# A third token block's u dots by gathered rows instead of by matmuls, with six row buffers, 80 candidate pairs and a new spread of the dots

## The chip, the cores and the metric

The kernel runs on one core of a Trainium2 chip. The metric is device time in microseconds of one execution, the median of several runs of the same program. Everything is float32; large products go through float32r matmuls on a high and a low part of each operand.

## The reference, cut to what matters

The layer works on 1024 tokens of width 1024: a projection, retention and sliding-window attention, an output projection with a layer norm (this gives `h`), and then the PEER feed-forward, which is where the change lies:

```python
q = (xt @ w_pq).reshape(T, H, 2, PEER_HALF)                 # H = 8 heads
s = jnp.einsum('thpd,hpkd->thpk', q, sub_keys)              # 128 keys on each of 2 sides
s1, i1 = lax.top_k(s[:, :, 0], K)                           # K = 16
s2, i2 = lax.top_k(s[:, :, 1], K)
cand = (s1[..., :, None] + s2[..., None, :]).reshape(T, H, K * K)
top_s, pos = lax.top_k(cand, K)                             # 16 of the 256 pairs
g = jax.nn.softmax(top_s, axis=-1)
u = jnp.take(u_tab, ib, axis=0)                             # 128 experts a token (8 heads x 16)
a = jax.nn.gelu(jnp.einsum('cd,ced->ce', xb, u), approximate=False) * gb
y = jnp.einsum('ce,ced->cd', a, jnp.take(v_tab, ib, axis=0))
```

`u_tab` and `v_tab` have 16384 rows (128 x 128 experts) of 1024 numbers. Both inputs of a pair sum are sorted, since a top-k gives them in falling order.

## The kernel before, in words

The 1024 tokens are 8 blocks of 128 (`TB`). The program runs five stages one after the other: `project`, `attend`, `score` (queries, key scores, and most of the top-k of blocks 0 and 1), `experts_in` (everything with `u`), `experts_out` (everything with `v`).

A block can meet the experts in two ways. **By matmuls**: TensorE multiplies all 16384 experts with the block's tokens, and a dense table of gates, zero except at the chosen experts, picks. **By rows**: GpSimd gathers, for one of the 128 choices at a time, each token's own row of `u` (an indirect DMA of 128 rows of 4 KB, 512 KB), and VectorE takes the dot product of each row with the token's `h` (`dot`, L1276 to L1286). `UB = 2` blocks go by rows in `u`, `GB = 2` blocks by rows in `v`; the other six go by matmuls in both.

**experts_in** is written out by hand as a schedule. It has 8 turns (`s`), one for 16 expert tiles each, and a turn has 32 slots (`k`), two for a tile. In an even slot TensorE does the tile's first product (`z_first`, 8 slices x 3 matmuls, 512 columns), in an odd one the rest (`z_rest`, 24 matmuls of 256 columns), L1093 to L1107. ScalarE splits off the high part of each `u` tile (L795) and takes z out of PSUM (L1175); GpSimd subtracts for the low part (`lo`, L799); SyncE loads the tiles two ahead, each when the low part before it in the same buffer is done (L1063). Every engine goes through the same slots in the same order:

- VectorE in slot `k` of turn `s`: one-hot tables for the gates (`make_hot`, L1269, in turns 2 to 7, 32 in a turn, built against a copy of iota in PSUM), one piece of the top-k of block `s + 2` (`top_piece`, turns 0 to 5: per quarter turn of 8 slots, `side` twice and `pairs` for each of two heads, then `names` in the seventh), then this slot's dots (`own_rows`).
- TensorE in slot `k`: the z product, then the gate matmuls of the tables of the slot before (`gates`, L1109: they need ScalarE's scaled copy of the table, L1141, and `make_hot` waits for the matmuls of two tables before). At slot 0 of turns 2 to 7 it transposes the next block's choices (L1122 to L1130) and for that waits for `found_in`, which VectorE raises at the end of a block's top-k.
- GpSimd in slot `k`: the low part of the next tile (even slots), then the gathers of this slot's dots, `EARLY = 2` ahead; a gather waits until the dot that last used its buffer is done (`row_used`, L1214). The ring has `RING = 3` buffers.
- `PER_TURN = [24, 34, 27, 27, 27, 27, 45, 45]` says how many of the 256 dots fall into each turn.

Before the first turn VectorE finishes the last head of blocks 0 and 1 and raises `picked_in`, without which no row of them can be gathered (L1297 to L1306). `top16` (L725) is max, find, replace, max, find, on 128 scores for a side and on 256 sums for the pairs. `names` (L750) splits each position into its two ranks (a shift and a mask), compares them with 16 places (L758), multiplies by the key numbers (L762) and sums (L764). Six gate blocks (tokens of blocks 2 to 7) go out to memory as `gates`, z of the same six as `z`.

In the last turn SyncE loads the first z, gates and v of the next stage (L1070 to L1087), ScalarE takes their Gelu and VectorE multiplies by the gates (`first_product`).

**experts_out** runs 32 rounds of 4 experts' groups; TensorE's matmuls (L1443 to L1445) follow one another, ScalarE takes the Gelu of z, VectorE multiplies it by the gates (`product`), splits and adds; the rows of blocks 0 and 1 of `v` go through a ring of 4.

The memory plan matters: one region, `room` (class `Ahead`), is carved twice, once for top-k scratch (`TopK.__init__`, L711 to L716) and once for the next stage's first inputs.

## Time and profile before

| | us |
|---|---|
| median of 3 runs (3078.38 to 3083.45) | 3078.61 |
| the profiled execution: its time | 3082.5 |
| its span, first to last instruction | 3080.7 |
| experts_in, from the first z matmul to the next stage | 741.7 to about 2001 |
| PE busy | 2980.4 (97%) |
| DVE busy | 2327.8 (76%) |
| ACT busy | 1204.8 (39%) |
| POOL busy | 1053.0 (34%) |

So 1.8 us lie outside the span. The profile's busy time of PE is modelled, since matmuls overlap: it says that PE had something in flight, and not that it was at its peak. "DMA share" is the mean busy share of the 16 DMA engines. PE is TensorE, PEld its weight loads, DVE is VectorE, ACT ScalarE, POOL GpSimd, SP SyncE.

### The profile page before, as it was taken

The numbers are of one execution on the slowest core, as the hardware profiler recorded it, in microseconds if no ns is written. First come the engines' busy times: TensorE is split into PE (matmuls) and PEld (weight loads), VectorE is DVE, ScalarE is ACT, GpSimd is POOL, SyncE is SP. The second block draws the span as 40 slices with busy tenths as digits, with TensorE's granted clock in tenths as the row PEclk, the third lists the DMA queues.
The fourth block names the chain that finished last, engine by engine and source line by source line (L and its number), as shares of the span: only waits on it lengthen the run. The fifth ranks groups of instructions, "written<-read, shape, count | busy, mean of one in ns | idle before, by whom it ended". The sixth has DMA issues, their size and how long they took to land. (4 is left out here: it accounts for less than half of the span.)

```text
span 3080.7 us, 42384 instructions
## 1 busy us (share of the span) xinstructions
PE 2980.4 (97%) x15866; PEld 2565.9 (83%) x15866; DVE 2327.8 (76%) x4289; ACT 1204.8 (39%) x2245; POOL 1053.0 (34%) x750
## 2 busy tenths in 40 slices
PE   7997998999999999999999999979999999999998
PEld 6887886888888899989898999868888888888887
DVE  4214775567988888888887556569998998999898
ACT  2112332222222566656566657533333333333331
POOL 3222221001455443443434454424433333333331
PEclk9997998999999999999999999989999999999999
DMA  4223222222677666666666888789988898888881
GB/s 169 84 89 123 104 97 83 72 79 69 236 247 255 228 225 234 223 246 241 240 231 250 288 299 301 290 297 317 321 299 302 283 313 292 295 307 296 298 306 74
DMA packets 291846, 693.46 MB, mean 225 GB/s; under 512 B 20304, under 2 KB 134352, under 8 KB 288464
## 3 DMA queue, kind: packets, MB, share of 16 engines
q1 hardware_dynamic: 189776, 315.61, 30.7%
q0 software_dynamic: 73728, 268.47, 24.4%
q10 hardware_dynamic: 28160, 106.96, 9.0%
q8 instruction: 113, 1.85, 0.2%
q14 instruction: 69, 0.57, 0.1%
HBM read 564.08 MB, written 126.88 MB: 224 GB/s over the span
## 5 line engine op out<-in xcount | busy, mean ns | idle before, releaser
L1443 PE MATMUL y_ps<-v_hi,a_hi 128*128 128x512 f32 x1536 | 600.1, 391 | 20.4 <-DVE y L1572 11.5
L1444 PE MATMUL y_ps<-v_lo,a_hi 128*128 128x512 f32 x1536 | 599.6, 390 | 0.0
L1445 PE MATMUL y_ps<-v_hi,a_lo 128*128 128x512 f32 x1536 | 599.4, 390 | 0.0
L799 POOL TENSOR_TENSOR u_lo<-u_raw,u_hi 128x1024 fp32r<-128x1024 f32 x128 | 314.6, 2458 | 725.0 <-ACT u_hi L795 724.0
L1104 PE MATMUL z_first<-hT_hi,u_hi 128*128 128x512 f32 x1024 | 409.9, 400 | 9.5 <-PEq L825 5.1
L1508 POOL DMA_INDIRECT v_rows<-in_v,room x192 | 259.7, 1353 | 463.1 <-DVE y L1555 439.2
L1106 PE MATMUL z_first<-hT_hi,u_lo 128*128 128x512 f32 x1024 | 401.3, 392 | 0.0
L1105 PE MATMUL z_first<-hT_lo,u_hi 128*128 128x512 f32 x1024 | 400.7, 391 | 0.0
L1443 PEld LDWEIGHTS y_ps<-v_hi,a_hi 128*128 128x128 f32 x1536 | 289.6, 189 | 81.6 <-issue 11.9
L1445 PEld LDWEIGHTS y_ps<-v_hi,a_lo 128*128 128x128 f32 x1536 | 289.6, 189 | 60.4
L1444 PEld LDWEIGHTS y_ps<-v_lo,a_hi 128*128 128x128 f32 x1536 | 289.6, 189 | 60.3
L1273 DVE TENSOR_TENSOR hot<-near,iT 128x1024 f32<-128x1024 f32 x192 | 234.1, 1222 | 124.2 <-PE g_ps L1114 122.2
L1572 DVE TENSOR_TENSOR y<-y_ps,y 128x512 f32<-128x512 f32 x384 | 255.2, 685 | 80.9 <-PE y_ps L1445 77.6
L1104 PE MATMUL z_rest<-hT_hi,u_hi 128*128 128x256 f32 x1024 | 297.0, 290 | 0.0
L1105 PE MATMUL z_rest<-hT_lo,u_hi 128*128 128x256 f32 x1024 | 289.7, 283 | 0.0
L1106 PE MATMUL z_rest<-hT_hi,u_lo 128*128 128x256 f32 x1024 | 289.6, 283 | 0.0
L1146 ACT ACTIVATE hot_g<-hot,gT 128x128 f32<-128x128 f32 x768 | 244.4, 390 | 77.7 <-DVE hot L1273 50.0
L1285 DVE CUSTOM_DVE_ANT_0 u_rows<-u_rows,h_ps 128x1024 f32<-128x1024 f32 x170 | 207.3, 1219 | 73.7 <-DMA u_rows<-in_u,room 62.0
L1555 DVE SCALAR_TENSOR_TENSOR y<-v_rows,a_rows,y 128x1024 f32<-128x1024 f32 x192 | 242.5, 1278 | 1.7 <-DMA v_rows<-in_v,room 1.7
L1475 ACT ACTIVATE v_hi<-room 128x1024 fp32r<-128x1024 f32 x128 | 135.4, 1058 | 271.7 <-DMA room<-in_v 267.9
L1104 PEld LDWEIGHTS z_first<-hT_hi,u_hi 128*128 128x128 f32 x1024 | 193.7, 189 | 46.4 <-issue 5.2
L1106 PEld LDWEIGHTS z_first<-hT_hi,u_lo 128*128 128x128 f32 x1024 | 193.3, 189 | 42.5
(195 smaller groups left out, 5829.4 us busy)
## 6 DMA issues: line engine op xcount, KB each, us to landing
u_raw<-in_uT SPq DMA_DIRECT2D x128, 512.0 KB
room<-in_v SPq DMA_DIRECT2D x128, 512.0 KB
z<-z_sb ACTq DMA_DIRECT2D x128, 384.0 KB
gates<-g_sb ACTq DMA_DIRECT2D x24, 2048.0 KB
room<-z SPq DMA_DIRECT2D x16, 1536.0 KB
z_in<-z SPq DMA_DIRECT2D x16, 1536.0 KB
g_in<-gates SPq DMA_DIRECT2D x16, 1536.0 KB
room<-gates SPq DMA_DIRECT2D x15, 1536.0 KB
```

The lines of the kernel that those rows point to most:

```text
L799: self.nc.gpsimd.tensor_tensor(self.u_lo[e][:], self.u_raw[e][:], self.u_hi[e][:].bitcast(F32), ALU.subtract).then_inc(self.u_lo_in[e], 1)
L1104: nc.tensor.matmul(o, u_hi[e][:, k], hT_hi[:, k, cols], start=(k == 0), stop=False)
L1105: nc.tensor.matmul(o, u_hi[e][:, k], hT_lo[:, k, cols], start=False, stop=False)
L1106: last = nc.tensor.matmul(o, u_lo[e][:, k], hT_hi[:, k, cols], start=False, stop=(k == KT - 1))
L1146: last = nc.scalar.activation(hot1_g[g][:, t], hot[g][:, 0, t], ACT.Copy, scale=gT[:, t0 + t:t0 + t + 1])
L1273: nc.vector.tensor_tensor(hot[g][:], bc(bc(iota_ps, 1, 4), 1, 2), bc(iT[:, :, t0:t0 + 4], 3, NK), ALU.is_equal).then_inc(hot_in[g], 1)
L1443: nc.tensor.matmul(o, ah, v_hi[p][:, i, c], start=(i == 0), stop=False)
L1444: nc.tensor.matmul(o, ah, v_lo[p][:, i, c], start=False, stop=False)
L1445: last = nc.tensor.matmul(o, al, v_hi[p][:, i, c], start=False, stop=(i == GROUP - 1))
L1508: nc.gpsimd.indirect_dma_start(out=rows_in[i % RING][:], out_offset=None, in_=d["v"].rearrange("a b c -> (a b) c"), in_offset=bass.Indirec ...
L1555: nc.vector.scalar_tensor_tensor(y[:, b], rows_in[i % RING][:], a_rows[:, b, slot:slot + 1], y[:, b], ALU.mult, ALU.add).then_inc(added[b], 1)
L1572: nc.vector.tensor_tensor(y[:, GB + s, c], y_ps[n % 8][:], y[:, GB + s, c], ALU.add).then_inc(y_read, 1)
```

## The change

Three blocks go by rows in `u` (`UB = 3`), two in `v` as before. So z is computed for 640 tokens: `z_first` has 384 columns and not 512. There are 384 dots and 384 gathers of `u` rows. Block 2's dots are turned into activations in turn 6 (a Gelu and a product, code that was there behind `if UB > GB`), and the gate matmuls spread them as they spread the gates of the other blocks: block 2 is the last of the six, in turn 7, with `kept` in the place of its gates. The gate blocks now come in the order 3, 4, 5, 6, 7, 2, so that at turn `s` the block whose top-k ended in turn `s - 1` is transposed; before, one turn lay between. The next stage takes block 2's values directly, without Gelu and product. The pairs are cut to 80: `top_piece` sums rank 0 and 1 with 16 ranks, 2 and 3 with 8, 4 to 7 with 4, 8 to 15 with 2, in four instructions, and a new `decode` gets the two ranks back. `names` loses its two small instructions and comes twice in every second quarter turn, in its seventh and eighth slot. The ring has six buffers, five ahead, two of them the v buffers of the next stage, whose loads now wait for the last dot.

```diff
-UB = 2
+UB = 3
...
+    KEPT = [(0, 2, 16), (2, 2, 8), (4, 4, 4), (8, 8, 2)]
...
     def pairs(self, link, b, h):
-        link(nc.vector.tensor_tensor(self.cand[:], bc(self.top[:, 0], 2, TOPK), bc(self.top[:, 1], 1, TOPK), ALU.add))
-        self.top16(link, self.cand[:].rearrange("p a b -> p (a b)"), self.cand_left[:],
-                   self.best[:, b % 2, h], self.pos[:, b % 2, h])
+        at = 0
+        for first, n, wide in self.KEPT:
+            part = self.cand[:, at:at + n * wide].rearrange("p (a c) -> p a c", c=wide)
+            last = nc.vector.tensor_tensor(part, bc(self.top[:, 0, first:first + n], 2, wide),
+                                           bc(self.top[:, 1, 0:wide], 1, n), ALU.add)
+            at += n * wide
+        link(last)
+        self.top16(link, self.cand[:], self.cand_left[:], self.best[:, b % 2, h], self.pos[:, b % 2, h])
+    def decode(self, link, b, half):
+        pos = self.pos[:, b % 2, half * PH // 2:(half + 1) * PH // 2]
+        row, col = self.ab[:, 0], self.ab[:, 1]
+        link(nc.vector.tensor_scalar(self.step, pos, 4, None, ALU.logical_shift_right))
+        link(nc.vector.tensor_scalar(self.step, self.step, 1, None, ALU.max))
+        nc.vector.tensor_scalar(self.past, self.step, 16, -16, ALU.mult, ALU.add)
+        link(nc.vector.tensor_scalar(self.step, self.step, -1, 5, ALU.mult, ALU.add))
+        link(nc.vector.tensor_tensor(col, pos, self.past, ALU.subtract))
+        link(nc.vector.tensor_tensor(row, col, self.step, ALU.logical_shift_right))
+        link(nc.vector.tensor_tensor(self.past, row, self.step, ALU.logical_shift_left))
+        link(nc.vector.tensor_tensor(col, col, self.past, ALU.subtract))
     def names(self, link, b, two):
-        nc.vector.tensor_scalar(self.ab[:, 0], pos, 4, None, ALU.logical_shift_right)
-        link(nc.vector.tensor_scalar(self.ab[:, 1], pos, 15, None, ALU.bitwise_and))
...
-    RING, EARLY = 3, 2
+    RING, EARLY = 6, 5
-    PER_TURN = [24, 34, 27, 27, 27, 27, 45, 45]
+    PER_TURN = [50, 60, 38, 38, 38, 38, 84, 38]
...
-            first = 6 if s == 0 else 0
-            before, n = sum(PER_TURN[:s]), SLOTS - first
+            first, end = 6 if s == 0 else 0, SLOTS // 2 if s == TB - 1 else SLOTS
+            n = end - first
...
                     if n == 0:
                         sp.wait_ge(found_in, TB - 2)
+                        sp.wait_ge(h_taken, UB)
...
                     elif n == 2:
+                        sp.wait_ge(row_used, UB * PH * TOPK)
                         for e in range(2):
                             sp.dma_start(ahead.v_raw[e][:], d["v"][e]).then_inc(ahead.v_here[e], 16)
...
-                    elif n == 6:
-                        tk.names(link, b, q)
-                    elif n == 7 and q == Q - 1:
-                        v.wait_ge(exps, b + 1)
-                        tk.gates(link, b)
+                    elif n == 6 and q % 2:
+                        tk.decode(link, b, q // 2)
+                        tk.names(link, b, q - 1)
+                    elif n == 7 and q % 2:
+                        tk.names(link, b, q)
+                        if q == Q - 1:
+                            v.wait_ge(exps, b + 1)
+                            tk.gates(link, b)
...
                 for b in range(2):
-                    tk.names(link, b, PH // 2 - 1)
+                    tk.decode(link, b, 1)
+                    for two in range(Q // 2, Q):
+                        tk.names(link, b, two)
```

## Rows read from the trace of the kernel before

**Rows 1.** Windows, one turn of experts_in each (turns 0, 2, 6, 7).

```profile
core 0: us, PE busy (x) PEld busy (x) DVE busy (x) ACT busy (x) POOL busy (x), PEclk, DMA share, GB/s
741.70:877.50 135.80, 132.93 (x734) 116.67 (x735) 120.42 (x344) 31.77 (x48) 60.96 (x40) 0.97 0.62 216
...
1013.40:1176.50 163.10, 163.10 (x1031) 147.27 (x1030) 138.99 (x316) 98.81 (x207) 67.75 (x45) 1.00 0.64 229
...
1665.70:1828.70 163.00, 163.00 (x1029) 147.06 (x1029) 95.37 (x130) 101.33 (x209) 79.83 (x60) 1.00 0.79 284
1828.70:2001.00 172.30, 167.24 (x1049) 150.20 (x1048) 97.02 (x134) 107.92 (x220) 78.63 (x60) 1.00 0.84 304
```

**Rows 2.** Waits of VectorE in turns 2 to 5 (first row), in turn 6 (second).

```profile
DVE hot L1273 <- PE g_ps L1114: 69.9, 36, 3.6
...
DVE u_rows L1285 <- DMA u_rows<-in_u,room: 28.2, 14, 3.3
```

**Rows 3.** Windows, the last stage (experts_out).

```profile
2001.00:3080.70 1079.70, 1050.61 (x4608) 868.41 (x4608) 958.35 (x1199) 342.75 (x507) 360.42 (x265) 0.99 0.83 285
```

**Rows 4.** Timeline of TensorE: start, duration; 24 z_rest matmuls, then 24 z_first.

```profile
1004.93 0.28 PE L1104 MATMUL z_rest<-hT_hi,u_hi 128*128 128x256 f32 x1
...
1007.80 0.40 PE L1104 MATMUL z_first<-hT_hi,u_hi 128*128 128x512 f32 x1
...
1013.27 0.28 PE L1104 MATMUL z_rest<-hT_hi,u_hi 128*128 128x256 f32 x1
```

**Rows 5.** Timeline of VectorE: the end of the top-k in turns 1 and 5.

```profile
1016.12 0.29 DVE L775 TENSOR_TENSOR found<-gap_e,gap_r 128x128 f32<-128x128 f32 x1
...
1670.54 0.29 DVE L775 TENSOR_TENSOR found<-gap_e,gap_r 128x128 f32<-128x128 f32 x1
```

**Rows 6.** Timeline of VectorE: sides, pairs and names in turn 0, dots in turn 6.

```profile
741.82 0.28 DVE L728 MAX8 top<-room 128x8 f32<-128x128 f32 x1
...
745.22 0.43 DVE L741 TENSOR_TENSOR room<-top 128x256 f32<-128x256 f32 x1
...
748.05 0.29 DVE L748 TENSOR_TENSOR gap<-best 128x128 f32<-128x128 f32 x1
...
784.53 1.23 DVE L758 TENSOR_TENSOR room<-ab,places 128x1024 f32<-128x1024 uint32 x1
...
788.38 1.23 DVE L1283 COPY h_ps<-h_own 128x1024 f32<-128x1024 f32 x1
...
1691.04 1.21 DVE L1285 CUSTOM_DVE_ANT_0 room<-room,h_ps 128x1024 f32<-128x1024 f32 x1
...
1692.40 1.22 DVE L1285 CUSTOM_DVE_ANT_0 u_rows<-u_rows,h_ps 128x1024 f32<-128x1024 f32 x1
```

**Rows 7.** Groups by form, whole span: line, engine, shapes, count, busy us, mean ns, idle.

```profile
L762 DVE TENSOR_TENSOR room<-room,top_i 128x512 f32<-128x512 f32 x64 | 70.9, 1148 | 1.1
...
L731 DVE MAX8 top<-room 128x8 f32<-128x128 f32 x128 | 37.8, 295 | 4.4
...
L741 DVE TENSOR_TENSOR room<-top 128x256 f32<-128x256 f32 x64 | 43.9, 686 | 0.6
...
L731 DVE MAX8 best<-room 128x8 f32<-128x256 f32 x64 | 27.4, 428 | 2.2
```

**Rows 8.** DMA queues in turn 6 (1665.7 to 1828.7).

```profile
q0 software_dynamic: 6337, 23.08, 40.3%
q10 hardware_dynamic: 2880, 14.68, 22.7%
q1 hardware_dynamic: 2305, 8.39, 15.3%
```

**Rows 9.** Windows: the fullest stretches of the DMA engines, and a cold TensorE.

```profile
1828.70:1853.00 24.30, 24.30 (x154) 21.85 (x154) 12.77 (x20) 13.11 (x29) 11.38 (x9) 1.00 0.97 363
2008.00:2033.00 25.00, 22.06 (x92) 17.75 (x90) 4.69 (x7) 3.58 (x5) 0.92 (x1) 0.95 1.05 372
...
280.00:300.00 20.00, 11.65 (x66) 10.34 (x63) 12.95 (x29) 12.97 (x28) 10.55 (x7) 0.67 0.59 205
```

More of the change, by code:

```diff
@@ L717, in __init__ @@
         self.top = sb("top", [P, 2, TOPK])
[L718 removed]
+        self.ab = sb("ab", [P, 2, PH // 2, TOPK], U32)
+        self.step, self.past = (sb(n, [P, PH // 2, TOPK], U32)[:] for n in ("step", "past"))
         self.top_i = sb("top_i", [P, 2, 2, PH, TOPK], U32)
@@ L945, in search @@
                     tk.pairs(link, b, h)
-                    if h % 2:
-                        tk.names(link, b, h // 2)
+                    if h % 4 == 3:
+                        tk.decode(link, b, h // 4)
+                        for two in range(2):
+                            tk.names(link, b, h // 4 * 2 + two)
                 def turn(h):
@@ L996, in experts_in @@
         g_sb = [sb(f"g_sb{b}", [P, NK, GT]) for b in range(2)]
-        rows_in = ahead.rows + [sb(f"u_rows{i}", [P, D]) for i in range(RING - len(ahead.rows))]
-        h_own = sb("h_own", [P, D])
-        kept = sb("kept", [P, 3, PH * TOPK])
+        rows_in = ahead.rows + ahead.v_raw
+        rows_in = rows_in + [sb(f"u_rows{i}", [P, D]) for i in range(RING - len(rows_in))]
+        h_own = tiles.h_own
+        kept = sb("kept", [P, 3, PH * TOPK]) if UB > GB else None
         z_first, z_rest = [bank(f"z_first{e}") for e in range(2)], bank("z_rest")
@@ L1025, in own_rows @@
         def own_rows(s, k):
-            first = 6 if s == 0 else 0
-            before, n = sum(PER_TURN[:s]), SLOTS - first
-            return range(before + PER_TURN[s] * max(k - first, 0) // n, before + PER_TURN[s] * max(k + 1 - first, 0) // n)
+            first, end = 6 if s == 0 else 0, SLOTS // 2 if s == TB - 1 else SLOTS
+            n = end - first
+            at = [sum(PER_TURN[:s]) + PER_TURN[s] * min(max(j - first, 0), n) // n for j in (k, k + 1)]
+            return range(at[0], at[1])
         def steps_at(s, k):
@@ L1622, in build @@
             tk = TopK(nc, inner, ahead)
-            tiles = ExpertTiles(nc, inner)
+            tiles = ExpertTiles(nc, inner, ahead)
             score(nc, d, hT_hi, hT_lo, tk, tiles, ahead)
```

15 lines of the change are left out of this document (9 added, 6 removed).

## The prediction

> **What bounds the kernel now.** I read the windows by turn first [rows 1], then the waits of VectorE [rows 2], then the steps on each engine. A turn of experts_in with gates lasts 163.1 us and TensorE is in flight all of it; VectorE is busy for 139 us of it, and in turns 2 to 5 it stands 69.9 us waiting for gate matmuls to give back a table buffer [rows 2]. So TensorE sets the pace and VectorE has some 17.5 us of room a turn. In turn 6, with 45 dots and no top-k, VectorE is busy for only 95 us, yet the DMA engines are at 0.79 and 28.2 us go to waiting for gathered rows (those of one buffer are not in that row) [rows 1, 2]. The last stage is TensorE's: 1050.6 of 1079.7 us in flight [rows 3]. The question is therefore what becomes the bound when TensorE's share shrinks: VectorE and the DMA engines both get more work.
>
> **TensorE.** 24 matmuls of 256 columns take 1007.80 - 1004.93 = 2.87 us, 24 of 512 take 1013.27 - 1007.80 = 5.47 us [rows 4]: 0.120 and 0.228 us each, 0.108 for 256 columns. With 384 columns I take the middle, 0.174; the bounds are 0.120 and 0.228 (a gain below nothing is excluded: nothing is added to the instruction). A turn has 16 x 24 of them, so it loses 384 x 0.054 = 20.7 us. What TensorE asks for is then 384 x (0.174 + 0.120) = 112.9 us in turns 0 and 1, and 163.1 - 20.7 = 142.4 in turns 2 to 7, 9.2 more at the end of the last (172.3 - 163.1, the hand-over, unchanged). Were nothing else in the way, 8 x 20.7 = 166 us would go.
>
> **VectorE's units** [rows 6, 7]. A side costs (745.22 - 741.82)/2 = 1.70 us. The pairs cost 748.05 - 745.22 = 2.83, of which five searches run over 256 sums: a max takes 428 ns over 256 and 295 over 128, 1.04 ns an element, so 176 elements fewer save 0.183. I give all five the same and get 0.91. The one sum of 0.43 becomes four of 16 or 32 elements; no row shows such small sums, bounds 0.3 and 0.9 in all, I take 0.45, as before. Names, from the compare on, cost 788.38 - 784.53 = 3.85 when nothing disturbs them. But the sum L741 has a mean of 0.686 against 0.43 in that stretch, and a multiply L762 1.148 against some 0.67: operations that read two SBUF tensors are now and then held up while GpSimd works. So pairs are 1.92 + 0.26 = 2.18 and names 3.85 + 2 x 0.48 = 4.8. Decode is eight small instructions, seven of them awaited: bounds 0.8 and 4 us, I take 0.25 each, so 1.9, and 0.6 for being held up once in four times. Dots: two in a row start 1.36 us apart, one followed by something else costs 1.14 [rows 6]; I take 1.28 where slots hold two or three and 1.17 for each of those added in turns 2 to 5.
>
> The Trainium skill (SBUF — State Buffer, section "SBUF: two separate sides") says that an operation with two SBUF inputs and a GpSimd operation exclude each other for a whole instruction. The trace agrees: the excess on L741 is there and the dots, whose `h` lies in PSUM, have none. It speaks against the change: each decode puts in five such operations. If each waited as long as a mean L741 does, a turn would be 2 x 5 x 0.26 - 1.2 = 1.4 us longer than in my sum.
>
> **Turns 0 and 1.** VectorE's prologue was 28.2 us. It gets a decode and a second names for each of two blocks, loses the two small instructions (0.6) and has cheaper pairs: 28.2 + 2 x (2.5 + 3.85 - 0.6 - 0.91) = 37.9. Top-k of a turn: 16 x 1.70 + 8 x 2.18 + 4 x 4.8 + 2 x 2.5 + 1.5 = 70.3. Turn 0 has 50 dots and a copy of h: 37.9 + 70.3 + 50 x 1.28 + 1.3 = 173.5. Turn 1: 70.3 + 60 x 1.28 + 0.9 = 148.0. That is far over TensorE's 112.9. TensorE can't run ahead: GpSimd issues each gather behind the dot that frees its buffer, and the next low part of `u` stands behind it on GpSimd's queue, so TensorE leads by three slots at most. VectorE ends turn 1 at 741.6 + 321.5 = 1063.1; before, the top-k of turn 1 ended at 1016.4 [rows 5]. **+46.7 us.**
>
> **Turns 2 to 5.** Before, 1016.4 to 1670.8, so 163.6 a turn, 17.5 of it waiting for gates: 146.1 of work. Cheaper pairs take 8 x 0.91 = 7.3, two decodes add 5.0, the two small instructions of names fall away (4 x 0.6 = 2.4), 11 dots add 11 x 1.17 and six of them, second in their slot, 0.23 more: 14.3. Sum 146.1 - 7.3 + 2.6 + 14.3 = 155.7, over TensorE's 142.4: VectorE is the bound here too. 4 x (155.7 - 163.6) = **-31.6 us.**
>
> **Turn 6.** VectorE asks for 32 tables x 1.14 + 84 x 1.28 + 6 = 150 us. The DMA engines ask for more. Of 163.1 us, 40.3% x 163.1 = 65.7 went to 23.08 MB of gathers, which at 0.5245 MB are 44, so 1.49 us each; 37.0 to z and gates and 24.9 to `u` tiles [rows 8]. After: 84 x 1.494 = 125.5, z and gates 34.4 (z is a sixth smaller), tiles 24.9, other queues 0.5: 185.3 us of all engines. Their share over 25 us reached 0.97 with gathers and 1.05 without [rows 9]; I take 1.01, 183.5 us against 163.1: **+20.4 us.** The six buffers don't help here; they cover latency, not throughput.
>
> **Turn 7.** Its first half holds all 38 dots: gathers 56.8, tiles 12.5, z 6.6, gates (23 of 32 tables) 15.2, the next stage's z and gates, now read in this half, 7.8 at the tiles' rate: 98.9, by 1.01 is 97.9 us. Its second half is TensorE's, 56.4 for z and 8.4 for gates, and 9.2 of hand-over: 171.9 against 172.3, **-0.4 us.** The v loads' new wait for the last dot stands ahead of the last four `u` tiles on SyncE's queue; the dots end in the slot in which it is reached, so it costs nothing unless VectorE is late, then as much as it is late by.
>
> **At nothing.** experts_out loses a Gelu, a product and a sixth of the z loads a round; TensorE hides them, and 0 is taken, -5 at most at its start. In `score` VectorE's names for two heads move to the prologue, where they are counted. GpSimd in turn 6 has 84 gathers and 16 low parts behind the DMA engines. The granted clock stays high in the turns; in a cold stretch with TensorE 58% busy it was 0.67 [rows 9], which would make turn 0's 112.9 into 168, still under 173.
>
> **Sum.** +46.7 - 31.6 + 20.4 - 0.4 = +35.1. The profiled execution took 3082.5 us, 1.8 of it outside the span: 3117.6. It stood 3.9 above the median, so against the median 3078.6 + 35.1 = **3114 us**, 1.1% slower.
>
> **Rivals.** *The DMA engines give what VectorE asks for* (the other side). Then turn 6 is 150 instead of 183.5 and turn 7 TensorE's 142.4 + 9.2 = 151.6: 3114 - 33.5 - 20.3 = 3060, faster. It decides at 66 MB in 150 us, 440 GB/s. For it: five-microsecond pieces of turn 7 went over 400 GB/s, when stores ran. Against it: the 24 us with gathers gave 363 GB/s [rows 9], and a gather took its 1.49 us at every load. The Trainium skill (DMA: Bandwidth & Descriptors, "Specifications") gives 435 GB/s as the fabric's ceiling and 358 for a core's HBM; by the first this rival would all but hold, and the rows so far bear out the second.
>
> *VectorE is cheaper too*: sums and decode at their lower bounds and dots at 1.14 take 6 us a turn off six turns, with the DMA engines as in the first rival: 3024; with the DMA engines as forecast, 3078, no change.
>
> *The heavy slots are not absorbed.* Decode and two names fall into two neighbouring slots, 16.7 us with their tables and dots where TensorE has 8.9, and the two light slots in the quarter before, 2.3 us each, can't be used ahead since tables wait for gate matmuls two back. What VectorE loses there is at most 4 x 2.1 = 8.4 us a turn, 34 in turns 2 to 5: 3148. Against it: an engine that is behind waits for nobody.
>
> *The narrower matmul is no shorter*, 0.228: turns 2 to 5 go back to 163, 3114 + 30 + 10 = 3154. Nothing in the rows speaks for it.
>
> **Numbers.** Forecast 0.55 (its own range 3090 to 3140), DMA engines give more 0.2, VectorE cheaper with it 0.05 and without it 0.06, heavy slots 0.11, matmul 0.03. 0.2% of the time, 6 us, is about what a measurement of this kernel can tell from no change. Faster 0.27 (the first rival, the second with it, and 0.02 of the second without it), no change 0.08 (the rest of that and what of the forecast's own spread falls there), slower 0.65. The range 3050 to 3150 leaves out the deepest case and some of the slow ends.
>
> **What would show it.** VectorE busy over 92% of turns 0 to 5 with hardly a wait for gates; turn 0 near 173 us, turns 2 to 5 near 156; TensorE waiting for low parts and tables; turn 6 near 184 with a DMA share near 1 and VectorE waiting for rows in spite of six buffers. It is wrong if turn 6 is at 150 with a share over 1.1, or if VectorE still waits for gate matmuls in turns 2 to 5.

## The result and the profile after

The changed kernel takes **3115.86 us** (median of 4 runs, 3107.47 to 3118.32) against 3080.39 for the kernel before on the same chip (4 runs, 3078.38 to 3083.45): a ratio of 1.0106, 95% interval 1.0094 to 1.0118. It is slower by about 35 us. The forecast was 3114 and slower, so its sign, its size and its range held; several of its terms didn't, and they cancelled. The profiled spans are 3112.1 and 3080.7 us, and the comparison by turns below is made between these two. Windows of the changed kernel, one a row: turns 0 to 5 (each to the end of VectorE's top-k), turns 6 and 7 (from TensorE's transposes), the last stage [rows 1, 3]:

```profile
core 0: us, PE busy (x) PEld busy (x) DVE busy (x) ACT busy (x) POOL busy (x), PEclk, DMA share, GB/s
741.30:920.00 178.70, 132.99 (x816) 130.72 (x816) 165.23 (x459) 34.33 (x55) 91.85 (x70) 0.87 0.73 253
920.00:1077.20 157.20, 119.76 (x744) 117.08 (x744) 147.06 (x383) 29.72 (x47) 95.47 (x76) 0.90 0.85 292
1077.20:1234.80 157.60, 145.26 (x1027) 144.21 (x1027) 146.47 (x372) 99.79 (x209) 76.02 (x54) 0.97 0.78 276
1234.80:1394.00 159.20, 147.86 (x1027) 146.80 (x1027) 143.95 (x371) 99.42 (x209) 76.09 (x54) 0.96 0.76 271
1394.00:1550.80 156.80, 145.71 (x1027) 144.65 (x1027) 145.30 (x371) 99.66 (x209) 76.12 (x54) 0.97 0.78 275
1550.80:1708.00 157.20, 145.78 (x1027) 144.72 (x1027) 146.85 (x372) 99.58 (x209) 74.83 (x54) 0.97 0.77 273
1710.70:1877.70 167.00, 152.44 (x1027) 150.46 (x1028) 136.93 (x201) 99.17 (x209) 116.59 (x100) 0.94 0.99 374
1877.70:2039.60 161.90, 145.39 (x1005) 142.65 (x1002) 91.05 (x120) 100.51 (x215) 69.58 (x52) 0.95 0.75 286
2039.60:3112.00 1072.40, 1050.31 (x4608) 868.44 (x4608) 938.20 (x1163) 322.82 (x473) 351.99 (x263) 0.99 0.82 280
```

VectorE is now busy for 90 to 94% of turns 0 to 5 (165.23 of 178.70; 143.95 of 159.20). TensorE's mean granted clock (as a share of full speed) was 0.97 in turn 0 and 1.00 in the turns after it in the kernel before [rows 1] and is 0.87 to 0.97 now: TensorE stands idle at places in a turn. In turn 6 the DMA share is 0.99. Where the 31.4 us between the spans came from (the marks are VectorE's end of the top-k in turns 1 and 5, TensorE's transposes at the start of turn 7, and the first matmul of the last stage; the forecast counted turns 6 and 7 between slightly other marks):

| stretch | forecast | measured |
|---|---|---|
| to VectorE's end of turn 1 | +46.7 | +60.8 (1077.2 for 1016.4) |
| turns 2 to 5 | -31.6 | -23.6 (630.8 for 654.4) |
| turn 6, to the transposes of turn 7 | +20.4 | +3.8 (1708.0 to 1877.7 for 1670.8 to 1836.7) |
| turn 7, to the last stage | -0.4 | -7.1 (to 2039.6 for 2005.8) |
| last stage | 0 | -2.5 (1072.4 for 1074.9) |

The end of the top-k in turns 1 and 5 [rows 5] is now:

```profile
1076.92 0.29 DVE L796 TENSOR_TENSOR found<-gap_e,gap_r 128x128 f32<-128x128 f32 x1
...
1707.71 0.29 DVE L796 TENSOR_TENSOR found<-gap_e,gap_r 128x128 f32<-128x128 f32 x1
```

Waits of TensorE from the end of turn 1 to the transposes of turn 6 (first two rows), and of VectorE in turns 2 to 5 [rows 2]: total us, times, longest.

```profile
PE g_ps L1158 <- DVEq L1366: 37.0, 5, 11.0
PE g_ps L1143 <- ACT g_sb L1186: 19.1, 8, 4.6
...
DVE hot L1305 <- PE g_ps L1143: 21.9, 17, 3.0
```

Both engines wait for each other. L1158 are the transposes at a turn's start and L1366 raises `found_in`: TensorE has done its slots and stands 6.4 to 6.6 us (11.0 before turn 2) until VectorE has finished the last one. In the kernel before, this wait is not in the trace: there a whole turn lay between the end of a block's top-k and its transposes. VectorE in turn still loses 5.5 us a turn to gate matmuls. The timeline of TensorE at the start of turn 3 shows what the stop leaves behind: start, duration, and in brackets the idle time before.

```profile
1237.53 0.90 PE L1158 MATMUL g_ps<-ident,found 128*128 128x128 f32 x3 [6.41 <-DVEq L1366]
...
1238.44 0.41 PE L1134 MATMUL z_rest<-hT_lo,u_hi 128*128 128x256 f32 x1
1238.65 0.41 PE L1135 MATMUL z_rest<-hT_hi,u_lo 128*128 128x256 f32 x1
...
1243.80 0.34 PE L1133 MATMUL z_first<-hT_hi,u_hi 128*128 128x384 f32 x1
1243.97 0.35 PE L1134 MATMUL z_first<-hT_lo,u_hi 128*128 128x384 f32 x1
...
2026.30 0.34 PE L1133 MATMUL z_first<-hT_hi,u_hi 128*128 128x384 f32 x1
2026.47 0.34 PE L1134 MATMUL z_first<-hT_lo,u_hi 128*128 128x384 f32 x1
```

After this stop the 256-column matmuls start 0.213 us apart for some 5 us, where 0.12 is usual: the granted clock of that stretch is 0.50, the lower level (1.2 GHz). Then it is 2.4 GHz again. After the other stops the slow stretch was shorter; the mean granted clock of the 5.5 us that follow was 0.51 here and 0.69 to 0.78 after the other four. A 384-column matmul takes 0.173 us.

VectorE's groups by form in turns 0 and 1, from the end of the prologue (first two rows), and in turns 2 to 5 (the others): count, busy us, mean ns [rows 7].

```profile
L748 DVE TENSOR_TENSOR room<-top 128x32 f32<-128x32 f32 x16 | 19.7, 1231 | 0.1
...
L764 DVE TENSOR_SCALAR step<-pos 128x64 uint32<-128x64 uint32 x4 | 9.6, 2391 | 0.0
...
L783 DVE TENSOR_TENSOR room<-room,top_i 128x512 f32<-128x512 f32 x32 | 27.0, 883 | 0.5
...
L748 DVE TENSOR_TENSOR room<-top 128x32 f32<-128x32 f32 x32 | 18.5, 578 | 0.0
...
L764 DVE TENSOR_SCALAR step<-pos 128x64 uint32<-128x64 uint32 x8 | 2.0, 245 | 0.0
```

A sum of 32 elements that takes 1231 ns and a shift of 64 that takes 2391 in one stretch and 245 in the other aren't computing for that long: they stand. The timelines of the two engines show what GpSimd does meanwhile, here for a shift in turn 0 (VectorE's row, then GpSimd's): it subtracts the low part of `u`, over the same 2.4 us.

```profile
826.14 2.40 DVE L764 TENSOR_SCALAR step<-pos 128x64 uint32<-128x64 uint32 x1
826.08 2.40 POOL L822 TENSOR_TENSOR u_lo<-u_raw,u_hi 128x1024 fp32r<-128x1024 f32 x1
```

The same shift at 904.77 took 2.39 us beside a low part that started at 904.69.

DMA queues in turn 6 [rows 8], and VectorE's waits there:

```profile
q0 software_dynamic: 11617, 42.33, 67.4%
q10 hardware_dynamic: 2723, 11.52, 16.8%
q1 hardware_dynamic: 2304, 8.39, 14.2%
```

```profile
DVE u_rows L1317 <- DMA u_rows<-in_u,room: 11.9, 5, 4.7
DVE room L1317 <- DMA room<-in_u,room: 9.4, 5, 4.5
```

VectorE waits for rows (21.3 us) and hardly for anything else. 42.33 MB are 80.7 gathers, which took 67.4% of 167.0 us, 1.39 us each; in the kernel before it was 1.49.

### The profile page after: what moved, and what is told of

Read it like the earlier page. It is cut to its first block and busy times, and to the rows that moved or that the text cites. A ratio compares the mean times of both kernels' runs of the same rounds, so it can differ in the third digit from the quotient of the medians.

```text
span 3112.1 us, 43064 instructions
## 1 busy us (share of the span) xinstructions
PE 2856.9 (92%) x15866; PEld 2558.0 (82%) x15866; DVE 2432.7 (78%) x4774; ACT 1169.3 (38%) x2214; POOL 1163.1 (37%) x878
## 5 line engine op out<-in xcount | busy, mean ns | idle before, releaser
L1133 PE MATMUL z_first<-hT_hi,u_hi 128*128 128x384 f32 x1024 | 364.8, 356 | 78.4 <-POOL u_lo L822 73.4
L1134 PE MATMUL z_first<-hT_lo,u_hi 128*128 128x384 f32 x1024 | 353.3, 345 | 0.0
L1135 PE MATMUL z_first<-hT_hi,u_lo 128*128 128x384 f32 x1024 | 353.2, 345 | 0.0
L1133 PEld LDWEIGHTS z_first<-hT_hi,u_hi 128*128 128x128 f32 x1024 | 202.1, 197 | 83.3 <-POOL u_lo L822 77.9
L1317 DVE CUSTOM_DVE_ANT_0 room<-room,h_ps 128x1024 f32<-128x1024 f32 x192 | 234.2, 1220 | 36.6 <-DMA room<-in_u,room 19.7
L1317 DVE CUSTOM_DVE_ANT_0 u_rows<-u_rows,h_ps 128x1024 f32<-128x1024 f32 x192 | 234.2, 1220 | 35.3 <-DMA u_rows<-in_u,room 17.8
L1143 PE MATMUL g_ps<-hot_g,hot 128*128 128x128 f32 x1536 | 211.3, 282 | 45.1 <-ACT hot_g L1175 22.9
```

The lines of the kernel that those rows point to most:

```text
L1133: nc.tensor.matmul(o, u_hi[e][:, k], hT_hi[:, k, cols], start=(k == 0), stop=False)
L1134: nc.tensor.matmul(o, u_hi[e][:, k], hT_lo[:, k, cols], start=False, stop=False)
L1135: last = nc.tensor.matmul(o, u_lo[e][:, k], hT_hi[:, k, cols], start=False, stop=(k == KT - 1))
L1317: nc.vector.tensor_tensor_reduce(rows_in[r][:], rows_in[r][:], h_ps[:], 1.0, 0.0, ALU.mult, ALU.add, ahead.z_rows[:, b, slot:slot + 1]).th ...
```

## The experiments

Twelve kernels ran, each beside the kernel before. Unless said otherwise they are edits of the changed kernel and compared with its 3116; ratios are those to the kernel before in the same batch.

### What bounds each turn

**half_dots.** Every dot over 512 of the 1024 columns.

```diff
-nc.vector.tensor_tensor_reduce(rows_in[r][:], rows_in[r][:], h_ps[:], ...
+nc.vector.tensor_tensor_reduce(rows_in[r][:, 0:512], rows_in[r][:, 0:512], h_ps[:, 0:512], ...
```

> The kernel after, with each dot product over 512 of the 1024 columns (the other half of every dot is left out, the gathers are whole). Theory, VectorE sets the pace in turns 0 to 5 and the DMA engines in turn 6: a dot costs VectorE 0.57 us less, so turn 0 falls from 178.6 us to about 150, turn 1 from 157 to about 130, where the DMA engines (share 0.85 of 157 us) take over, turns 2 to 5 from 157.7 to about 147, near TensorE's 142.4, and turn 6 stays at 165 to 167 although VectorE is at 60 per cent in it. Time about 3014 us, 3000 to 3035. Rival, the DMA engines or stalls of TensorE (low parts of u, granted clock 0.87 in turn 0) set turns 0 to 5: they move by less than 5 us each and the time stays over 3085. Rival, VectorE is the bound in turn 6 too: it falls to about 143.

Measured: 3050.66 (3049.77 to 3052.94), ratio 0.9906 (0.9891 to 0.9921). That is above the expected 3000 to 3035. Turns 0 and 1 together fell by 43.8 us (VectorE's end of turn 1 at 1033.1 for 1076.9): VectorE was their bound. Its busy time fell by 63.8; waits for gathered rows (23.0 us, 1.0 before) took up the rest, at a DMA share of 0.93 in turn 1. Turns 2 to 5 fell by only 3.8 each, to 153.9, though VectorE's work fell by 22 a turn (busy 123.3): so VectorE's work isn't alone there. TensorE still stopped 5.0 us at each turn's start and the clock was 0.97. Turn 6 was 163.3 for 167.0, with this window (it starts 1.6 us and ends 4.1 us later than the turn):

```profile
1652.40:1818.30 165.90, 153.64 (x1054) 152.11 (x1054) 94.36 (x204) 100.31 (x211) 120.23 (x103) 0.95 1.00 390
```

VectorE has 42 us less to do and the turn stays: turn 6 is the DMA engines'.

**half_rows2.** Gathers of half a row, and each dot takes that half twice.

```diff
-out=rows_in[r][:], out_offset=None, in_=d["u"],
+out=rows_in[r][:, 512:1024], out_offset=None, in_=d["u"].rearrange("e (a c) -> (e a) c", a=2),
```

> The kernel after, with gathers of rows of 512 numbers (2 KB, half the bytes; each dot takes that half twice, so VectorE does the same work). Theory, the DMA engines bound turn 6 and the first half of turn 7 only: turn 6 falls from 167.0 us to VectorE's 150 to 153, turn 7 with its hand-over from 161.9 to about 153, turns 0 to 5 stay within 2 us each. Time about 3093 us, 3085 to 3102. Rival, VectorE alone is the bound in turn 6: 165 us remain and the time stays at 3112 or more. Rival, the transfers slow turns 0 to 5 too: the time falls under 3080.

Measured: 3087.14 (3082.81 to 3090.06), ratio 1.0013 (1.0004 to 1.0023), as expected. VectorE's end of turn 5 stayed (1705.9 for 1707.7); turn 6 fell to 153.2 and turn 7 to 150.8. So of the changed kernel's time the DMA engines cost 14 us in turn 6 and 11 in turn 7, and nothing before.

**even.** 14 dots moved from turn 6 to turn 7, whose dots are spread over 26 slots in place of 16, the v loads one step later.

```diff
-    PER_TURN = [50, 60, 38, 38, 38, 38, 84, 38]
+    PER_TURN = [50, 60, 38, 38, 38, 38, 70, 52]
```

> The kernel after, with turn 6 at 70 dots and turn 7 at 52 spread over 26 slots (84 and 38 over 16), and the next stage's v loads issued behind the last u tiles. Theory, turn 6 is set by the DMA engines: of its 167 us 1.395 go to each gather, so it falls by 14 x 1.4 = 19 to about 148, and turn 7 rises by less, since its second half had a DMA share of 0.52: 26 slots at 135 and 6 of 3.5, with the hand-over about 166 against 162. Time about 3101 us, 3094 to 3108. Rival, VectorE or GpSimd bound turn 6 by order and not by the DMA engines: it falls by under 8 us. Rival, the hand-over waits for the v loads: no gain in all.

Measured: 3090.0 (3085.49 to 3093.9), ratio 1.0024 (1.0015 to 1.0034), better than expected: turn 6 is 152.8 and turn 7 152.0. The DMA time of the two turns can be shared out. The two halves of the changed kernel's turn 7, with shares of 1.01 and 0.52, show where the room was:

```profile
1877.70:1955.00 77.30, 71.58 (x495) 69.82 (x493) 64.70 (x90) 50.81 (x114) 48.38 (x41) 0.96 1.01 392
1955.00:2036.00 81.00, 73.81 (x512) 72.83 (x511) 24.51 (x27) 46.77 (x97) 19.15 (x8) 0.96 0.52 196
```

**ring3.** The row buffers as before the change, three with two gathers ahead.

```diff
-    RING, EARLY = 6, 5
+    RING, EARLY = 3, 2
```

> The kernel after with three row buffers and two gathers issued ahead in place of six and five; nothing is left out. Theory (turn 6 is bound by the DMA engines' bandwidth, share 0.99, so a few gathers in flight suffice only if one covers the latency of the next): with two ahead the engines run dry between gathers, since a gather takes about 1.4 us of the engines and some 4 us from issue to landing, so turn 6 grows from 172.5 us by 15 to 40 us, the other turns, where a gather is asked for every 2.6 us or more, by 5 us together, and the time is 3130 to 3165 us. Rival (the loads of v and the stores keep the engines busy whatever the number of gathers in flight, so the buffers are worth nothing): 3110 to 3122 us. Second rival (turns 2 to 5 need the buffers too, since the dots come in bunches): each of them longer by 3 us or more, 3170 us or more.

Measured: 3279.66 (3277.01 to 3286.18), ratio 1.0645 (1.0628 to 1.0661): slower by 164 us, far outside the expectation, and by the second rival. Turns 0 and 1 were 19 and 22 us longer, turns 2 to 5 166.3 each (+8.6), turn 6 227.1 (+60.1) and turn 7 188.4 (+26.5). Window, queue and wait of turn 6:

```profile
1786.60:2013.80 227.20, 165.75 (x1028) 161.08 (x1029) 135.56 (x198) 97.98 (x209) 115.00 (x98) 0.87 0.80 276
```

```profile
q0 software_dynamic: 11719, 42.70, 55.1%
```

```profile
DVE room L1317 <- DMA room<-in_u,room: 88.9, 51, 6.4
```

With two gathers ahead the share is 0.80, VectorE stands for nearly 90 us, and a gather costs the engines more, not less: 55.1% of 227.2 over 81.4 gathers is 1.54 us, against 1.39 with five ahead (and 1.36 to 1.40 in turn 6 of half_dots, even and three, which all have six buffers).

### The hold-ups of VectorE

**psum_top.** Side 0's sixteen values and the scratch of `decode` lie in PSUM, in free columns of the bank that holds iota.

```diff
+        tk.tops[0] = near[:, 128:144]
+        tk.step, tk.past = (near[:, c:c + 64].bitcast(U32)... for c in (192, 256))
```

> The kernel after, with the sorted ranks of side 0 and the decode's two scratch tables in PSUM, so that the pair sums and the decode no longer read two SBUF tensors or copy from SBUF to SBUF in their first and last steps. Theory, VectorE sets turns 0 and 1 and GpSimd's low part of u holds these operations up there by some 28 us (the first pair sum 1231 ns for 170 or so, 16 of them, the first shift of the decode 2391 for 245, 4 of them, both by row of the profile): turns 0 and 1 fall from 336 to about 312 us, turns 2 to 5 by 1 to 3 each. Time about 3086 us, 3075 to 3098. Rival, the hold-up only moves to the next operation that reads two SBUF tensors (the multiplies of names, the copies): at most 8 us gained. Rival, turns 0 and 1 are not VectorE's: no gain.

Measured: 3088.02 (3084.58 to 3094.16), ratio 1.002 (1.0011 to 1.0029), as expected. VectorE ended turn 1 at 1048.1 for 1076.9. Its groups of turns 2 to 5:

```profile
L780 DVE TENSOR_TENSOR room<-ab,places 128x1024 f32<-128x1024 uint32 x16 | 27.9, 1743 | 0.3
...
L749 DVE TENSOR_TENSOR room<-near,top 128x32 f32<-128x32 f32 x32 | 5.8, 181 | 0.0
```

The first sum takes 181 ns and not 578 (1231 in turns 0 and 1), on the same 32 elements: with one operand in PSUM it isn't held up. The shift of `decode`, now written to PSUM, took 222 ns in turns 0 and 1 and not 2391. Some of the hold-up moves on to the next operation with two SBUF inputs, the compare L780 (1743 ns for 1225). Turns 2 to 5 stayed at 157.7 though VectorE's busy time in turns 3 to 5 fell from 436.1 to 427.5 us.

### Turns 2 to 5

**full_pairs.** 256 pairs and the old split, everything else as changed.

```diff
-    KEPT = [(0, 2, 16), (2, 2, 8), (4, 4, 4), (8, 8, 2)]
+    KEPT = [(0, 16, 16)]
...
     def decode(self, link, b, half):
+        nc.vector.tensor_scalar(row, pos, 4, None, ALU.logical_shift_right)
+        link(nc.vector.tensor_scalar(col, pos, 15, None, ALU.bitwise_and))
```

> The kernel after with all 256 pair sums and the old split of a position (a shift and a mask) in place of 80 sums and the eight instructions of the decode. Theory, VectorE sets the pace in turns 0 to 5: each turn gets 8 x 0.91 us longer by the searches and 2 x 1.6 shorter by the missing decode, so some 4 us a turn, 25 in all, 3140 us, 3128 to 3150. Rival, what counts in these turns is not VectorE's work but waits on others: no change, within 6 us of 3116. Rival, the decode costs more than it looks, because it is held up by GpSimd's low part each time (2.4 us in turns 0 and 1): 3116 to 3126.

Measured: 3113.81 (3113.12 to 3114.84), ratio 1.011 (1.0094 to 1.0125): no change, where 24 us were expected. The shift of the old split was held up in it (mean 1157 ns for eight, turns 2 to 5). Turns 2 to 5 stayed at 157.5. Either the longer searches and the eight small instructions weigh nearly the same, or these turns follow the coupling of the two engines more than VectorE's sum; this run alone doesn't tell which.

**pairs_alone.** The kernel before with the 80 pairs, `decode` and the new places of the names alone.

```diff
-        link(nc.vector.tensor_tensor(self.cand[:], bc(self.top[:, 0], 2, TOPK), bc(self.top[:, 1], 1, TOPK), ALU.add))
+        for first, n, wide in self.KEPT:
...
-                    elif n == 6:
+                    elif n == 6 and q % 2:
+                        tk.decode(link, b, q // 2)
+                        tk.names(link, b, q - 1)
+                    elif n == 7 and q % 2:
                         tk.names(link, b, q)
```

> The kernel BEFORE with one part of the change alone: 80 candidate pairs in place of 256, with the decoding of their places and the new places of the names; blocks, row buffers and the spread of the dots stay as before. Nothing is left out. Theory (the kernel before is bound by TensorE in turns 1 to 5, with some 17 us of idle VectorE a turn): no change, within 6 us of the kernel before's 3081, as taking the 80 pairs out of the kernel after changed nothing either. Rival (the decoding with the names at two places of a turn stalls TensorE here too, since only a few row buffers and one block of ranks lie between the engines): 10 to 25 us slower. Second rival (a shorter VectorE queue lets the turn's hot vectors come earlier): 8 us or more faster.

Measured: 3103.69 (3100.58 to 3109.73), ratio 1.0069 (1.0053 to 1.0085): slower by 22 us; the rival was right in size. About a third of it comes before turn 2: TensorE stands once for 10.4 us in turn 0, for a low part (2.8 us before), behind VectorE's longer prologue, and its transposes of turn 2 come 6.6 us later. The rest comes in turns 2 to 6. Three of its turns (3 to 5; a turn of before has 163.1 us [rows 1]), and VectorE's wait in them:

```profile
1193.55:1360.75 167.20, 163.50 (x1029) 147.07 (x1027) 134.37 (x349) 101.10 (x209) 63.24 (x43) 1.00 0.64 230
1360.75:1526.23 165.48, 163.63 (x1028) 147.13 (x1027) 133.74 (x350) 101.07 (x209) 65.54 (x45) 1.00 0.64 233
1526.23:1694.65 168.42, 164.80 (x1029) 148.51 (x1028) 134.40 (x349) 101.21 (x209) 64.74 (x44) 0.99 0.63 227
```

```profile
DVE hot L1298 <- PE g_ps L1136: 82.5, 36, 4.5
```

VectorE is busy for 134 us in place of 140 and stands 27.5 us a turn for gate matmuls, where it had 17.5; and yet TensorE, with no gap before, now has gaps of 2 to 4 us a turn. An engine with less to do makes the other wait. By the order of the slots the reason is that `decode` and the names come in two neighbouring ones, while only two table buffers lie between the engines; no run spread them in this kernel. The mean over a turn says nothing of that.

**dots_first.** In each slot the dots ahead of the top-k piece.

```diff
-                        if s < TB - 2:
-                            top_piece(s, k // 8, k % 8)
                         for i in own_rows(s, k):
                             dot(i)
+                        if s < TB - 2:
+                            top_piece(s, k // 8, k % 8)
```

> The kernel after with two lines swapped on VectorE: in each slot the dots come before the piece of the top-k. Theory, a good part of what turns 0 to 5 lasted beyond my sum is the hold-up of operations with two SBUF inputs by GpSimd's low part of u, which is released by the dot just before: in turns 0 and 1 the first sum of the pairs has a mean of 1231 ns against 170 or so undisturbed (16 of them, 17 us), the first shift of the decode 2391 against 245 (4, 9 us), the copy after the gates 1303 (2, 2 us), and in turns 2 to 5 these sums 578 (32, 13 us) and the multiplies 883 against 690 (32, 6 us). With the dots, whose h lies in PSUM, behind the low part's start, most of these 47 us go: turns 0 and 1 together from 336 to about 312 us, turns 2 to 5 from 157.7 to about 154 each. Time about 3080 us, 3070 to 3092. Rival, the hold-ups are chance and the order does not matter: 3110 to 3120. Rival, the dots now wait for their rows, issued later relative to them: row waits of over 10 us in turns 0 to 5 and no gain.

Measured: 3132.11 (3128.02 to 3136.03), ratio 1.0167 (1.0153 to 1.0181), slower, not faster. In turns 0 and 1 the shift of `decode` took 190 ns, but the first sum was still at 1148 on average and the compare (L779) at 2310 for 1223, so the hold-ups only changed place. Turns 2 to 5 took 163.2 each; TensorE's five stops at the starts of turns 2 to 6 grew from 37.0 to 49.9 us in all, and its waits for g_sb (ScalarE taking the gates out of PSUM) from 19.1 to 27.8.

**late_transpose.** The transposes in slot 2 and tables in slots 3 to 30, so that TensorE has two slots to do while VectorE finishes.

```diff
-    GATE_SLOTS = [SLOTS - 2] * (DB - 1) + [21]
+    GATE_SLOTS = [SLOTS - 4] * (DB - 1) + [20]
```

> The kernel after, with the transposes of a block's choices in slot 2 of the turn and not in slot 0, and the tables in slots 3 to 30. New theory after half_dots and full_pairs, which moved turns 2 to 5 by little: there TensorE's own 142.4 us are lengthened by a wait at each turn's start, 6.4 us until VectorE has ended the top-k of the turn before (its last two slots hold two names and the gates, 14 us against TensorE's 9), and by the slow clock that follows the wait (3 us more); VectorE's work is 152. With two z products of slack the wait at the start of turns 2 to 6 goes: turns 2 to 5 fall from 157.7 to VectorE's 152 to 153, the wait before turn 2 (11 us) partly. Time about 3092 us, 3085 to 3102. Rival, VectorE's work alone sets these turns (the forecast's theory): the wait moves to another place and the time stays within 6 us of 3116. Rival, TensorE's chain alone: turns 2 to 5 fall to 147 or less, time under 3078.

Measured: 3133.6 (3131.49 to 3145.08), ratio 1.0176 (1.016 to 1.0191), a miss: 3092 was expected, and turns 2 to 5 took 162.0 each. TensorE's waits in turns 3 to 5:

```profile
PE g_ps L1143 <- ACT hot_g L1175: 19.1, 10, 3.5
PE z_first L1133 <- POOL u_lo L822: 17.4, 3, 5.8
PE g_ps L1143 <- ACT g_sb L1186: 4.0, 5, 1.0
```

The stop at the turn's start is there again, 5.8 us, but for a low part, which GpSimd has in its queue behind gathers that wait for VectorE's dots. So two slots more before the transposes don't let TensorE get ahead of VectorE. The tables, now in 28 slots, wait more too.

**names_each.** `decode` and one `names` in slot 6 of every quarter turn, in place of `decode` and two `names` every second quarter.

```diff
-                    elif n == 6 and q % 2:
-                        tk.decode(link, b, q // 2)
-                        tk.names(link, b, q - 1)
+                    elif n == 6:
+                        tk.decode(link, b, q)
                         tk.names(link, b, q)
```

> The kernel after, but the pair ranks are decoded once per quarter of a turn (four times two heads) instead of once per half (twice four heads), and the names of each quarter come in their own slot 6 rather than two by two in slots 6 and 7; in the prologue one decoding and one block of names per two heads. Nothing is left out. Theory (in turns 2 to 5 the heavy slots, one with the decoding and names and the next with names again, make VectorE and TensorE wait for one another in turn): with the names spread, turns 2 to 5 fall from 157.7 us to about 152 each although VectorE has more to do (two decodings more, each about 1.7 us, so +3.4 us of work a turn), turn 0 and turn 1 stay within 5 us, and the time is about 3095 us (3082 to 3105). Rival (what VectorE has to do sets these turns): the +3.4 us of work a turn come out whole and the time is 3130 us or more. Second rival (neither: the stop at each turn's start takes up whatever is gained or lost): turns 2 to 5 within 1 us of 157.7 and the time within 6 us of 3116.

Measured: 3124.2 (3119.52 to 3125.73), ratio 1.0128 (1.0113 to 1.0144). Neither the theory nor the first rival's 3130: the stop at a turn's start fell from 6.5 to 2.4 us as meant, but turns 2 to 5 took 159.6. VectorE was busy for 452.4 of 477.7 us in turns 3 to 5, 150.8 a turn. A decode costs 2.4 us rather than 1.7, since its operations are held up, its first one for instance:

```profile
L765 DVE TENSOR_SCALAR step<-pos 128x32 uint32<-128x32 uint32 x12 | 9.2, 769 | 0.0
```

The bunching was less, and VectorE, busy for 95% of the turn, was near its bound with the hold-ups in it; TensorE still waited 22.4 us in these three turns for scaled tables (hot_g).

**three.** psum_top, even and names_each in one kernel.

```diff
+        tk.tops[0] = near[:, 128:144]
...
-    PER_TURN = [50, 60, 38, 38, 38, 38, 84, 38]
+    PER_TURN = [50, 60, 38, 38, 38, 38, 70, 52]
...
-                    elif n == 6 and q % 2:
+                    elif n == 6:
```

> Three edits at once on the kernel after: the top values of side 0 and the decoding's scratch in PSUM (alone it gave 28 us), turn 6 with 70 token-gathers and turn 7 with 52 over 26 slots (alone 26 us), and the names in each quarter of a turn (in this same batch alone). Nothing is left out. Theory: the three lie in different turns (0 and 1; 6 and 7; 2 to 5), so their gains add: 3116 - 28 - 26 - some 20 = about 3042 us (3030 to 3065), below the kernel before by about 1.2%. Rival (the gains overlap, since what is gained in an earlier turn is waited for in a later one): 3070 us or more, within 0.4% of the kernel before. If the names give nothing alone, the sum of the other two is 3062 us.

Measured: **3029.24 us** (3027.14 to 3033.33) against 3081.98, ratio 0.9827 (0.9813 to 0.984): faster than the kernel before by 53 us and than the changed one by 87. The expectation was that the gains add, 3030 to 3065. They did more than add: the parts alone gave -28, -26 and +8, which is 3070; the other 41 us exist only together, and 39 of them lie in turns 2 to 5. Windows of turns 0, 1, 2 to 5 in one, 6 and 7:

```profile
741.00:900.80 159.80, 131.97 (x814) 130.14 (x815) 148.40 (x466) 32.67 (x53) 93.22 (x70) 0.90 0.77 275
900.80:1048.40 147.60, 120.51 (x748) 117.76 (x746) 137.08 (x400) 31.17 (x49) 97.73 (x76) 0.93 0.89 313
1048.40:1649.40 601.00, 577.28 (x4106) 571.06 (x4107) 571.47 (x1547) 396.86 (x835) 301.26 (x217) 0.99 0.79 286
1652.00:1803.00 151.00, 145.42 (x1026) 144.16 (x1027) 121.47 (x178) 99.64 (x209) 105.33 (x88) 0.98 0.99 377
1803.00:1955.00 152.00, 141.91 (x1006) 140.13 (x1004) 104.50 (x145) 100.71 (x215) 81.42 (x65) 0.98 0.90 346
```

Turns 2 to 5 take 150.3 each where the hold-ups' cure alone left them at 157.7 and the spread names alone at 159.6. TensorE's waits in turns 3 to 5 fell to 17.4 us from 33.6 (32.4 in names_each) and its clock is 0.99:

```profile
PE g_ps L1160 <- DVEq L1365: 7.3, 3, 2.4
PE g_ps L1145 <- ACT hot_g L1177: 6.4, 9, 1.7
PE g_ps L1145 <- ACT g_sb L1188: 3.7, 4, 1.1
```

So two limits lay close together (157.7 and 159.6 us a turn), the bunched work and VectorE's sum with its hold-ups, and lifting one only showed the other. That the pair of these two edits does it, without the third, is not shown by a run of its own; the third changes only turns 6 and 7.

**three_full.** The same with 256 pairs, split by a shift and a mask.

```diff
-    KEPT = [(0, 2, 16), (2, 2, 8), (4, 4, 4), (8, 8, 2)]
+    KEPT = [(0, 16, 16)]
```

> The kernel of the run before this (the three edits together) with all 256 candidate pairs in place of 80 and the places split by a shift and a mask, so with eight operations of decoding a quarter of a turn down to two; nothing is left out. The question is whether the 80 pairs are worth anything once VectorE is the bound of turns 2 to 5. Theory (the shorter third search and the decoding cancel): by the rows of the three edits, a third search of 245 + 235 + 226 + 245 + 235 = 1186 ns over 80 pairs becomes 428 + 419 + 410 + 428 + 419 = 2104 ns over 256, +7.3 us a turn of eight heads; four sums of together 676 ns become one of some 420 ns, -2.0 us; four decodings of 1.53 us lose six of their eight operations, -4.6 us; together +0.7 us a turn, some +5 us over turns 0 to 5 and a time of 3034 us (3026 to 3044). Rival (the decoding is hidden in gaps, the search is not): the whole +5 us a turn comes out, 3060 us or more. Second rival (the decoding is what costs, through its eight links): 3020 us or less.

Measured: 3060.51 (3057.52 to 3063.71), ratio 0.9933 (0.992 to 0.9947): 31 us slower than with 80 pairs, at the first rival's figure and not at 3034, though not by its reason. Turns 2 to 5 took 154.0 (+3.7), turn 1 8.5 more, turn 0 3.7. In turns 2 to 5 most of it is a hold-up again, and not the search: the shift, which writes to SBUF here, took 897 ns in place of some 200, 2.8 us a turn.

```profile
L766 DVE TENSOR_SCALAR ab<-pos 128x32 uint32<-128x32 uint32 x8 | 7.2, 897 | 0.0
```

With the 0.7 us of the count that makes 3.5 of the 3.7. The 8.5 us of turn 1 it doesn't explain; that stays open.

## Why the prediction was right, and where it wasn't

The total came within 2 us, but by luck: the errors of the stretches were +14, +8, -17, -7 and -3 us, in the order of the table, and sum to -4. The account below goes term by term.

**TensorE: right.** 0.173 us for 384 columns against 0.174. That its demand is 142.4 us in turns 2 to 7 stays an estimate, since no turn was measured that TensorE alone bounds.

**Turns 0 and 1: the bound right, the hold-ups too small.** VectorE's prologue grew by 10.0 us (forecast 9.7), and both turns are VectorE's (half_dots). The forecast's sum was 321.5 us; 335.9 were measured. The term that failed is what operations lose to GpSimd, some 14 us in these turns: 8 x 2 x 0.26 on the sums, 4 x 0.6 on `decode`, 8 x 0.96 on the names. Measured: 16 x (1.231 - 0.181) = 16.8 on the first sum, 4 x (2.391 - 0.22) = 8.7 on the shift, 48 x (0.218 - 0.165) = 2.5 on the other sums, 28.0 in all and none on the names (their multiply is at 690 ns). psum_top took 28.8 us away, 26 to 28 of them its own (experiments that leave these turns alone ended turn 1 at 1074.5 to 1075.9, a little before the changed kernel's 1076.9). It doesn't look like chance that they are longer than the average taken from before: the end of a dot frees a buffer, GpSimd issues the gather that waited for it and then subtracts the low part, and the piece of the top-k comes right then. In turn 1 a gather starts at 984.20 after such a wait, the low part at 985.16 and the shift at 985.22. That this order is the rule for the sums too is argued; dots_first, which changed it, moved the hold-up away from the shift but not from the sums. Small sums cost 0.68 us, inside the bounds of 0.3 and 0.9 but 0.23 over the value taken, 3.6 us in the two turns. Hold-ups and small sums together were 17.4 us too low where the turns were off by 14.4, so the other terms were some 3 us too high. The forecast also counted five operations with two SBUF inputs in a `decode`; the edit has four. The Trainium skill (SBUF — State Buffer, section "SBUF: two separate sides") says that besides operations with two SBUF inputs those in a two-port mode exclude GpSimd; the shift, which has one input, was held for 2.2 us, which fits that rule if it ran in such a mode, and no row here shows its mode. The forecast's warning about `decode` stood on the two-input ones.

**Turns 2 to 5: size right, mechanism half right.** 157.7 measured, 155.7 forecast. The forecast took VectorE for the only bound, and said that a wait for gate matmuls would prove it wrong: there are 5.5 us of it a turn. half_dots shows the rest: 22 us less work of VectorE gives 3.8. The bound is the two engines in turn. When VectorE does the heavy slots, the last ones of a turn among them, TensorE runs out of work, stops 6.5 us, and then runs at 1.2 GHz for 3 to 5 us; after that VectorE waits for it. The stop is at the transposes, and the change itself took away the turn that lay between them and the top-k before; the forecast put no price on that. No run gave it back: late_transpose moved the transposes by two slots only. The rival "heavy slots are not absorbed" had the bunching in it, with up to 8.4 us a turn, and was given 0.11. The argument against it, "an engine that is behind waits for nobody", was wrong, since the one behind changes within a turn; pairs_alone points to it even in the kernel before, where TensorE had no gap and VectorE 17.5 us of room.

**Cheaper pairs: nothing as scheduled.** The forecast counted -7.3 + 5.0 - 2.4 = -4.7 us a turn for pairs, decode and the dropped split, and got none of it (full_pairs, 2 us faster without them); alone on the kernel before they cost 22 us, a third of it ahead of turn 2. In the kernel with the three edits they are worth 31 us (three_full), though part of that is the held-up shift of the old split.

**Turn 6: bound right, price too high.** The DMA engines were at 0.99 (forecast 1.01), but the turn took 167.0 us and not 183.5. Three things made up the 20 us of engine time too much: gathers, 112.6 us and not 125.5 (80.7 of them fell into the turn and not 84, the rest having been started before; 1.39 us each and not 1.49); z and gates 28.1 for 34.4; tiles 23.7 for 24.9. The failed step is "the six buffers don't help here; they cover latency, not throughput": by ring3 a gather costs 1.54 us of engine time with two ahead, by the changed kernel 1.39 with five. The first rival, by which the DMA engines give all that VectorE asks, is out as well: at a share of 0.99 they moved 374 GB/s, where it needed 440. The Trainium skill (DMA: Bandwidth & Descriptors, section "Specifications") has 358 GB/s for a core's HBM and 435 for the fabric; the 374 to 390 GB/s measured in turn 6 of the changed kernel and of half_dots lie between: the first is no hard limit for this mix of transfers, and the second wasn't reached.

**Turn 7:** 161.9 us from the transposes to the next stage, 169.1 before; the forecast was 171.9 for 172.3, between the marks of rows 1. Its first half was bound by the DMA engines (1.01, 392 GB/s) but took 77.3 us and not 97.9, much as in turn 6: gathers took 44.1 us of engine time and not 56.8 (32.7 fell into it and not 38, 1.35 us each), stores 16.8 for 21.8, loads 17.2 for 20.3.

**At nothing.** The last stage gained 2.5 us, within the 5 given. The v loads' new wait cost nothing that the trace shows. What was never costed is the buffers: the forecast left the six as a matter of latency, and without them the same change is 164 us dearer (ring3). Of these, 76 us lie in turns 0 to 5, where VectorE waits for rows as well (46.0 us in turns 0 and 1 with three buffers, 1.0 with six): the deeper ring lets the dots of a slot come in bunches.

## What to carry to other kernels

Where two engines hand work to one another through a few buffers, the turn's sum for each is only a lower bound: look at the slots in a row that are heavier than the buffers between can cover, spread them, and count what the stop does to TensorE's clock. Before counting a small VectorE operation at its element time, look whether GpSimd works beside it and whether its operands all lie in SBUF; putting one operand and the scratch in PSUM was worth 28 us here. And when an edit alone does nothing, its mechanism may still be there: the next limit can be a few us away, so try the cures together. The three edits gave 87 us where their parts sum to 46.

## What wasn't expected of the hardware

- After a stop of 6.4 us in a TensorE that is otherwise busy, the next 5 us ran at the lower clock level (matmuls 0.213 us apart, not 0.12). Stops of 2.4 us could do it too: in the kernel with the three edits two of four were followed by some 3 us at 1.2 GHz, in names_each three of four; after stops of 1.2 us in three_full none of four was.
- A gather of 512 KB took 1.54 us of the engines' time with two ahead and 1.39 with five, at shares of 0.80 and 0.99.
- A shift of 64 numbers a partition on VectorE took 2391 ns beside GpSimd's subtraction in turns 0 and 1 and 245 in turns 2 to 5, by when it comes and not by what it does.
